# Window attention of a two-layer backbone: one head a step, or two heads a step with features-by-tokens values

### What is the reference?

```python
def window_attention(q, k, v, k_ctx, v_ctx, sink):
    # q (B,L,Hq,Dh); k,v (B,L,Hkv,Dh); k_ctx,v_ctx (B,C,Hkv,Dh); sink (Hq,)
...
    s_loc = jnp.einsum('bnqhgd,bnkhd->bnhgqk', qb, kb).astype(jnp.float32) * scale
    s_ctx = jnp.einsum('bnqhgd,bchd->bnhgqc', qb, k_ctx).astype(jnp.float32) * scale
...
    mask = (jnp.abs(qpos - kpos) <= WINDOW) & (kpos >= 0) & (kpos < L)
    s_loc = jnp.where(mask[None, :, None, None], s_loc, -jnp.inf)
...
    p = jax.nn.softmax(jnp.concatenate([s_loc, s_ctx, s_sink], axis=-1), axis=-1)
...
    o = (jnp.einsum('bnhgqk,bnkhd->bnqhgd', p_loc, vb)
         + jnp.einsum('bnhgqc,bchd->bnqhgd', p_ctx, v_ctx))
    return o.reshape(B, L, ATTN_WIDTH)

def mixer_ab(...):
...
    y = jnp.concatenate([window_attention(q, k, v, kc, vc, sink),
                         spatial_gating(u, g, w_s, b_s)], axis=-1) @ w_out

def reference(...):
    for i in range(DEPTH):
        m = jax.nn.silu(c) @ w_mod[i] + b_mod[i]
        sh1, sc1, g1, sh2, sc2, g2 = [t[:, None, :] for t in jnp.split(m, 6, axis=-1)]
        h = rmsnorm(x, norm_g[i, 0]) * (1.0 + sc1) + sh1
        y = mixer_ab(...) if i % 2 == 0 else hyena(...)
        x = x + g1 * y
        h2 = rmsnorm(x, norm_g[i, 1]) * (1.0 + sc2) + sh2
        x = x + g2 * moe(h2, ...)
    return rmsnorm(x, final_g)
```

### What does the change do?

Attention now takes 16 steps of two heads. The scores of the two heads use the two halves of the partitions, near keys of one beside context keys of the other. VectorE masks and reduces both heads in one instruction each; the probabilities are divided by their sum before they are turned. In the last matmul the values are the weights and the turned probabilities move, so that the result is features by tokens, the two heads on the two halves of the partitions, and is copied straight into the features-major tile. The values of a step are issued after the turning of the next. The gate's half of the mixture is turned ahead of attention, and the rows of the output weights are loaded in the order that suits this layout. Buffers for two heads take twice the room; one of the buffers for turned probabilities lies in the tile of modulation rows.

```diff
@@ -243,7 +243,7 @@
         for n in range(12):
             W_MOD[1].append(add((KD, 512, rows8(w_mod[1], n * 512, 512), 0, 512)))
         for n in range(2):
-            W_OUT[0].append(add((KD, 512, rows8(w_out_ab[0], n * 512, 512), 0, 512)))
+            W_OUT[0].append(add((KD, 512, w_out_ab[0].rearrange("(k p) n -> p k n", p=P)[:, :, n * 512:(n + 1) * 512], 0, 512)))
 
         def add_shared(l):
             W_SH[l] = add((KD, 512, rows8(ws_gate[l], 0, FE), 0, FE), (KD, 512, rows8(ws_up[l], 0, FE), FE, 2 * FE), slot=0)
@@ -276,7 +276,7 @@
         stats = {n: sum(stat_steps[m] for m in NORMS[:i]) for i, n in enumerate(NORMS)}
         make("row_used", "tables_in", "ws_in", "kv_mm", "kv_act", "kv_dve", "q_mm", "q_dve",
              "gu_mm", "gu_act", "qk_tp", "qk_ev", "ws_tp", "ws_ev", "sg_ln", "sg_sq", "sg_ms", "sg_mm", "sg_done",
-             "s_mm", "s_dve", "s_act", "s_max", "p_act", "pt_mm", "pt_out", "o_mm", "o_dve",
+             "s_mm", "s_dve", "s_act", "s_max", "p_act", "p_dve", "sc_mm", "pt_mm", "pt_out", "o_mm", "o_dve",
              "mt_tp", "mt_turned", "yo_mm", "yo_dve")
         for l in range(2):
             make(*[f"{n}_{l}" for n in (
@@ -296,7 +296,7 @@
 
         PICK = A3(52, 2, P)
         MROWS = [A(53, 512), A(55, 512)]
-        MROW1 = A(90, 512)
+        MROW1 = A(78, 512)
         BMOD = [HT[0:1, :, :].rearrange("p k t -> p (k t)"), A(80, 2 * D, 1)]
         MODC = A(112, 2 * D)
         CX = A3(64, NC, D)
@@ -315,9 +315,9 @@
         QT = A3(64, 4, T)
         KT = A3(72, 2, T)
         KCT = A3(76, 2, CTX)
-        SS = [A(80, 640), A(82.5, 640)]
-        PB = [A(85, 640), A(87.5, 640)]
-        PT = [A(56, 640), A(58.5, 640)]
+        SS = [A3(80, 2, 640), A3(85, 2, 640)]
+        PB = [A3(90, 2, 640), A3(95, 2, 640)]
+        PT = [A(56, 1280), MODR[:, 0:1280]]
         WST = A3(92, SG_G, P)
         WSR = A3(96, SG_G, P)
         SGT = MODR[:, 0:2048]
@@ -520,7 +520,7 @@
                                   tmp[m % 2].rearrange("p (j k) -> p j k", k=KD),
                                   rowB.rearrange("p (j k) -> p j k", k=KD), ALU.add).then_inc(sem("h"), 1)
 
-        def pe_turn(pe, src, dst_sem, nt, strided=False, norm=None):
+        def pe_turn(pe, src, dst_sem, nt, norm=None):
 
             for m in range(nt) if isinstance(nt, int) else nt:
                 if norm is not None:
@@ -528,8 +528,7 @@
                 for kk in range(2):
                     for j in range(4):
                         k = 4 * kk + j
-                        s = src[:, m, k:k + 8 * (P - 1) + 1:8] if strided else src[:, m, k * P:(k + 1) * P]
-                        mm = pe.transpose(ps[:, 2 * m + kk, j * P:(j + 1) * P], s, ident)
+                        mm = pe.transpose(ps[:, 2 * m + kk, j * P:(j + 1) * P], src[:, m, k * P:(k + 1) * P], ident)
                     mm.then_inc(sem(dst_sem), 1)
 
         def turned(eng, copy, dst, dst_sem, done, nt, kk, norm=None):
@@ -715,149 +714,205 @@
                                          UG[:, :, cols], ALU.add, ALU.mult).then_inc(sem("sg_done"), 1)
 
 
-        UNITS = [(m, h) for m in range(NT) for h in range(N_Q)]
+        PAIRS = [(m, i) for m in range(NT) for i in range(N_Q // 2)]
 
         def span(m):
             lo, hi = max(m - 1, 0), min(m + 2, NT)
             return lo, hi, (hi - lo) * P
 
+        def pe_mix_turn(pe):
+            pe.wait_ge(sem("sg_done"), SG_G)
+            for m in range(NT):
+                for j in range(4):
+                    mm = pe.transpose(ps[:, 3 + m, j * P:(j + 1) * P], MIX[:, m, ATT_W + j * P:ATT_W + (j + 1) * P], ident)
+                mm.then_inc(sem("mt_tp"), 1)
+
+        def mix_turned(eng, copy, tiles):
+            for m in tiles:
+                eng.wait_ge(sem("mt_tp"), m + 1)
+                copy(HT[:, 4:8, m * P:(m + 1) * P], ps[:, 3 + m, :].rearrange("p (k t) -> p k t", k=4)) \
+                    .then_inc(sem("mt_turned"), 1)
+
         def pe_attention(pe):
-            pe.wait_ge(sem("sg_done"), SG_G)
 
             def scores(u):
-                m, h = UNITS[u]
+                m, i = PAIRS[u]
                 lo, hi, n = span(m)
-                r = slice(HD * (h % 2), HD * (h % 2) + HD)
-                if u >= 2:
-                    pe.wait_ge(sem("s_dve"), u - 1)
-                    pe.wait_ge(sem("s_act"), u - 1)
-                qT = QT[r, h // 2, m * P:(m + 1) * P]
-                pe.matmul(ps[:, 2 * (u % 2), 0:n], qT, KT[r, h // 4, lo * P:hi * P], start=True, stop=True)
-                pe.matmul(ps[:, 2 * (u % 2) + 1, 0:CTX], qT, KCT[r, h // 4, :], start=True, stop=True) \
-                    .then_inc(sem("s_mm"), 1)
+                if u:
+                    pe.wait_ge(sem("s_dve"), u)
+                    pe.wait_ge(sem("s_act"), u)
+                half = [slice(0, HD), slice(HD, 2 * HD)]
+
+                def with_ctx(a):
+                    return pe.matmul(ps[:, 2, a * CTX:(a + 1) * CTX], QT[half[a], i, m * P:(m + 1) * P],
+                                     KCT[half[a], i // 2, :], start=True, stop=True)
+
+                def with_near(a):
+                    return pe.matmul(ps[:, a, 0:n], QT[half[a], i, m * P:(m + 1) * P],
+                                     KT[half[a], i // 2, lo * P:hi * P], start=True, stop=True)
+                with_ctx(1).then_inc(sem("sc_mm"), 1)
+                with_near(0)
+                pe.wait_ge(sem("sc_mm"), u + 1)
+                with_ctx(0).then_inc(sem("s_mm"), 1)
+                with_near(1).then_inc(sem("s_mm"), 1)
 
             def turn(u):
-                m, h = UNITS[u]
-                n = span(m)[2] // P + NC
-                pe.wait_ge(sem("p_act"), u + 1)
+                n = span(PAIRS[u][0])[2] // P + NC
+                pe.wait_ge(sem("p_dve"), 2 * u + 2)
                 if u:
                     pe.wait_ge(sem("pt_out"), 2 * u)
-                for b in range(n):
-                    mm = pe.transpose(ps[:, 4 + b // 4, (b % 4) * P:(b % 4 + 1) * P], PB[u % 2][:, b * P:(b + 1) * P], ident)
+                else:
+                    pe.wait_ge(sem("mt_turned"), NT)
+                for x in range(2 * n):
+                    mm = pe.transpose(ps[:, 3 + x // 4, (x % 4) * P:(x % 4 + 1) * P],
+                                      PB[u % 2][:, x // n, (x % n) * P:(x % n + 1) * P], ident)
                 mm.then_inc(sem("pt_mm"), 1)
 
             def values(u):
-                m, h = UNITS[u]
+                m, i = PAIRS[u]
                 lo, hi, n = span(m)
-                g = slice(HD * (h // 4), HD * (h // 4) + HD)
+                g = slice(HD * (i // 2), HD * (i // 2) + HD)
                 pe.wait_ge(sem("pt_out"), 2 * u + 2)
                 if u:
                     pe.wait_ge(sem("o_dve"), u)
                 nb = n // P + NC
                 for b in range(nb):
                     vb = V[:, lo + b, g] if b < hi - lo else VC[:, b - (hi - lo), g]
-                    mm = pe.matmul(ps[:, 6, 0:HD], PT[u % 2][:, b * P:(b + 1) * P], vb,
-                                   start=b == 0, stop=b == nb - 1)
+                    for a in range(2):
+                        x = a * nb + b
+                        mm = pe.matmul(ps[HD * a:HD * a + HD, 6, 0:P], vb, PT[u % 2][:, x * P:(x + 1) * P],
+                                       start=b == 0, stop=b == nb - 1)
                 mm.then_inc(sem("o_mm"), 1)
 
             scores(0)
-            for u in range(len(UNITS)):
-                if u + 1 < len(UNITS):
+            for u in range(len(PAIRS)):
+                if u + 1 < len(PAIRS):
                     scores(u + 1)
-                pe_mod_1(pe, 2 * u)
+                pe_mod_1(pe, 4 * u)
+                pe_mod_1(pe, 4 * u + 1)
                 turn(u)
-                pe_mod_1(pe, 2 * u + 1)
-                values(u)
+                pe_mod_1(pe, 4 * u + 2)
+                if u:
+                    values(u - 1)
+                pe_mod_1(pe, 4 * u + 3)
+            values(len(PAIRS) - 1)
 
         def act_attention(act):
             act.wait_ge(sem("tables_in"), 48)
 
             def scale_ctx(u):
-                n = span(UNITS[u][0])[2]
-                act.wait_ge(sem("s_mm"), u + 1)
+                n = span(PAIRS[u][0])[2]
+                act.wait_ge(sem("s_mm"), 2 * u + 2)
                 if u >= 2:
-                    act.wait_ge(sem("p_act"), u - 1)
-                act.activation(SS[u % 2][:, n:n + CTX], ps[:, 2 * (u % 2) + 1, 0:CTX], ACT.Copy, scale=HD ** -0.5) \
-                    .then_inc(sem("s_act"), 1)
+                    act.wait_ge(sem("p_act"), 2 * u - 2)
+                act.activation(SS[u % 2][:, :, n:n + CTX], ps[:, 2, :].rearrange("p (a t) -> p a t", a=2), ACT.Copy,
+                               scale=HD ** -0.5).then_inc(sem("s_act"), 1)
 
             def exps(u):
-                m, h = UNITS[u]
-                n = span(m)[2] + CTX
+                n = span(PAIRS[u][0])[2] + CTX
                 act.wait_ge(sem("s_max"), u + 1)
```

(113 more changed lines are left out.)

### What did one profiled run look like?

The page is one execution under the profiler, slowest core; times in us unless marked ns, Lnnn a source line. Parts: engine busy times, 40 slices in busy tenths (PEclk is TensorE's granted clock), DMA queues, the critical chain, the costliest instruction groups (busy, mean ns, idle before and its releaser), DMA issues.

```text
span 2393.0 us, 25113 instructions
## 1 busy us (share of the span) xinstructions
PE 2171.6 (91%) x9506; PEld 975.8 (41%) x9506; DVE 845.3 (35%) x1419; ACT 424.3 (18%) x844; POOL 218.0 (9%) x197
## 2 busy tenths in 40 slices
PE   5898888989999999996789999999798999999976
PEld 1444445444233334342345445454432333433432
DVE  2424433453211111111668668664522111111106
ACT  2103332111111111111022211111011111111111
POOL 0000000001111111110001000000011111111100
PEclk8999876989999999998899999999899999999988
DMA  9623432048999999997831111022489999999976
GB/s 364 222 98 122 141 125 101 23 175 333 406 413 407 412 413 411 362 411 292 287 107 49 49 35 31 18 90 92 181 315 399 412 416 416 411 407 375 411 271 238
DMA packets 151852, 612.54 MB, mean 256 GB/s; under 512 B 20123, under 2 KB 41747, under 8 KB 102196
## 3 DMA queue, kind: packets, MB, share of 16 engines
q1 hardware_dynamic: 125240, 543.82, 58.2%
q0 software_dynamic: 26496, 67.15, 7.2%
HBM read 585.71 MB, written 54.55 MB: 268 GB/s over the span
## 4 chain that ended last, share of the span: by engine, by line
PE 69%; DMA 18%; DVE 8%; issue 3%; SPq 2%; ACT 1%; POOL 0%; DVEq 0%; POOLq 0%; ACTq 0%; PEldq 0%
PE ps L1309 21%; DMA arena<-in_w_up 11%; PE ps L1328 9%; PE ps L1767 5%; PE ps L869 4%; PE ps L566 3%; PE ps L1819 3%; PE ps L1300 3%; PE ps L1840 2%; PE ps L1576 2%; PE ps L759 2%; PE ps L407 2%; DMA modulation_rows<-in_w_up 2%; PE ps L1261 1%; DMA features_major<-expert_rows 1%
## 5 line engine op out<-in xcount | busy, mean ns | idle before, releaser
L1309 PE MATMUL ps<-arena 128*32 128x512 f32 (+2 forms) x2528 | 641.5, 611 | 43.2 <-DMA arena<-in_w_up 30.7
L1309 PEld LDWEIGHTS ps<-arena 128*32 128x32 f32 (+2 forms) x2528 | 209.6, 135 | 373.5 <-issue 370.9
L1328 PE MATMUL ps<-arena 128*32 128x512 f32 (+2 forms) x1696 | 334.2, 596 | 1.2 <-DVE arena L1438 1.2
L1432 DVE TENSOR_TENSOR arena<-arena,ps 128x256 f32<-128x256 f32 x92 | 56.5, 614 | 675.2 <-ACT arena L1378 675.2
L1309 PE MATMUL ps<-modulation_rows,arena 128*32 128x512 f32 (+2 forms) x864 | 244.3, 599 | 5.2 <-DMA arena<-in_w_up 5.1
L1476 POOL DMA_INDIRECT arena<-h_rows,arena x92 | 93.6, 1017 | 1319.9 <-DVEq L1201 680.5
L1328 PEld LDWEIGHTS ps<-arena 128*32 128x32 f32 (+2 forms) x1696 | 105.5, 129 | 164.4 <-issue 162.8
L1767 PE MATMUL ps<-features_major,arena 128*128 128x512 f32 x384 | 167.8, 593 | 0.0
L1438 DVE COPY arena<-ps 128x512 f32<-128x512 f32 x92 | 63.6, 691 | 269.8 <-PE ps L1328 269.8
L1378 ACT ACTIVATE arena<-ps 128x256 f32<-128x256 f32 x92 | 35.3, 383 | 672.3 <-PE ps L1309 672.3
L1481 POOL DMA_INDIRECT expert_rows<-arena x92 | 96.8, 1052 | 352.1 <-DVE arena L1438 347.5
(11 more groups left out here) (307 smaller groups left out, 2159.0 us busy)
## 6 DMA issues: line engine op xcount, KB each, us to landing
arena<-in_w_down SPq DMA_DIRECT2D x128, 1024.0 KB, 13.8
arena<-in_w_gate SPq DMA_DIRECT2D x96, 1024.0 KB, 10.1
arena<-in_w_up SPq DMA_DIRECT2D x96, 1024.0 KB, 14.1
arena<-in_w_mod SPq DMA_DIRECT2D x24, 2048.0 KB, 10.0
modulation_rows<-in_w_gate SPq DMA_DIRECT2D x32, 1024.0 KB, 12.7
modulation_rows<-in_w_up SPq DMA_DIRECT2D x32, 1024.0 KB, 18.2
features_major<-expert_rows SPq DMA_DIRECT2D x44, 512.0 KB, 5.0
arena<-in_w_in_c SPq DMA_DIRECT2D x12, 1024.0 KB, 5.3
```

The source lines that it names most:

```text
L1309: mm = pe.matmul(ps[lo:hi, 2 + p, :].rearrange("p (h f) -> p h f", h=2), EXT[p][:, k, lo:hi], WGU[s][:, :, k, :], start=k == 0, stop=k == ...
L1328: mm = pe.matmul(ps[lo:hi, 5 + h, :], EAT[p][:, k, lo:hi], WD[s][:, k, h * 512:(h + 1) * 512], start=k == 0, stop=k == 1)
```

### What were the times without the change?

| what | value |
|---|---|
| median of 3 runs | 2400.55 us (2378.17 to 2407.9) |
| profiled execution | 2394.78 us, span 2393.0 us |
| TensorE busy, whole span | 2171.6 us (91%) |
| VectorE, ScalarE busy, whole span | 845.3 us (35%), 424.3 us (18%) |
| mean granted TensorE clock | 0.937 |
| attention, first score to last division | 214.3 us to 407.9 us |
| turning of the token-major tile | 407.9 us to 413.9 us |
| exponential of 128x640 (ScalarE) | 0.82 us |
| modulation matmuls of layer 1 within attention | 31.6 us and 19.9 us busy |

### What was expected?

TensorE was taken to set attention's pace, at a mix of its two clock levels. Terms -28 - 12 - 13 - 4 + 8 = -49 gave 2352 us, 8 times in 10 within 2320 to 2386.

### Did it help?

The edit saved 2.6% of the run time.

The changed kernel takes 2323.8 us (median of 4 runs, 2320.74 to 2326.11) against 2389.45 us for the kernel before beside it. The ratio is 0.9736, with a 95% interval of 0.9681 to 0.9792. The profiled execution has a span of 2324.3 us at a mean granted clock of 0.954, where it was 2393.0 us at 0.937.

A forecast was written before the change was run, and what follows sets the result against it.

The forecast's parts named there:

- attention's gain would carry through to the end: Whole kernel: everything behind attention starts on its end, so the forecast 49 us gain reaches the total.
- the turning at the end: End of attention: 6.1 us of turning moves ahead, 16 tiles instead of 32, overlapping poorly there; -4 us.
- hidden waits: Attention's values: they waited 18.8 us, mostly for copies of the turned probabilities; staggering hides most of that, -13 us.
- chain of VectorE and ScalarE: Attention steps: serial masks, reductions, exponentials, divisions, copies take 6.4 or 7.8 us, 16 steps about 115 us; +8 us.
- the mix of high and low clock would stay: Layer 0 attention: clock between 0.98 and 0.59; TensorE still binds in low stretches, the chain in high ones.
- at full clock throughout about -75 us: Attention: the gain if TensorE kept full clock throughout, against only -10 us at the low level throughout.
- the 6.5 us that the forecast gave for full clock: Attention: TensorE's need per step of two heads at full clock, against 11 to 12 us at the low level.
- Scores of two heads at once: Attention's scores, 56.5 us: two heads at once on the two row halves should about halve that, -28 us.
- Values with weights and moving side swapped: Attention's values, 46.9 us: values as weights, half as wide, two heads on separate columns, take off a quarter, -12 us.
- The way to slower: Attention: no row overlap, no narrow-load gain, low clock from added waits; 16 steps of 13.5 us, near 2420 us; slower 0.04.

### Why the forecast held, and where its steps missed

The forecast was 2352 us, 49 us less than the median then known, with a range of 2320 to 2386 us. Measured were 2323.8 us, 65.6 us less than the kernel before beside it, near the range's lower end. The direction was right, and so was that attention's gain would carry through to the end. The sum was too small, because the largest term was left at nothing. That it still came within the range is in part luck, since two errors of opposite sign met. Paired scores, swapped values and the turning at the end were put at 44 us, and with both forms of matmul taken back attention lost 22.9 us. All the rest was put at 5 us (13 for hidden waits, less 8 for the chain of VectorE and ScalarE), and the kernel with the rest alone was 50.7 us faster in attention than before.

**The main cause is TensorE's clock.** In the kernel before, attention took 200.9 us at a mean granted clock of 0.75; the changed kernel took 127.3 us at 0.95. With the scores of the kernel before contracted over all 128 rows instead of 64, and nothing else changed in number, length or order of instructions, the clock stood at 1.00 and attention took 152.3 us. So 48.6 us were there to be had by the clock alone, against 73.6 us that the change gained. The changed kernel doesn't need the new forms of matmul for its clock. With pairing and the new form of the values both undone, but two heads a step kept and the values of a step still issued behind the turning of the next (the staggering), the clock was 0.94 and attention 150.2 us. With the staggering undone and the rest kept, the clock was 0.75 and attention 197.6 us, but that order also has 16 waits for a division, of up to 4.4 us. In the kernel before TensorE never waited longer than 1.3 us.

**The step that failed: that the mix of high and low clock would stay.** The forecast took every term from rows at the mixed clock and offered "at full clock throughout about -75 us" as a bound, not as a likely case. Low stretches in which TensorE still sets the pace were taken to remain. The runs showed instead a clock of 0.95 and 102.8 us of TensorE's work, 6.4 us a step, close to the 6.5 us that the forecast gave for full clock; attention's gain of 73.6 us is close to that bound. The trace of the kernel before had a sign: from 312 to 320 us TensorE was busy without a break and still at 0.50 of its clock. The Trainium skill, in TensorE: Matmul & The Clock Gate, section "HAM oscillation — how this bites in real kernels", explains falls of the clock by waits between bursts of matmuls. By that rule the unstaggered order should fall back, and it did, with TensorE idle for 62.7 us of 197.1 in waits of up to 4.4 us. The four falls that are left in the changed kernel each stand at or behind a wait of 2.0 to 2.8 us. But the clock of the kernel before was low with no wait over 1.3 us, and there the rows point to the scores: with nearly the same idle time (22.9 and 24.3 us) the clock was 0.75 with scores on half of the rows and 1.00 with scores on all of them. The share of idle time alone doesn't order the runs either: with only the pairing taken back TensorE idled for 18.2 of 134.4 us, a larger share than before the change (22.9 of 200.5 us), with scores on half of the rows as before, and its clock was 0.96. Filled rows are one remedy, two heads a step in staggered order another; by what the second one works isn't shown.

**Scores of two heads at once, -28 us forecast.** The halves do overlap, as forecast: matmuls of both start at the same 280.77 us. But with the pairing alone taken back attention grew by 7.6 us. TensorE was busy for 13.4 us more at the upper clock, and 5.8 us of that fell into idle time. The term was mis-sized because it halved 56.5 us read at the mixed clock (with all rows filled and the clock at 1.00 the scores of the kernel before took 43.2 us), and took every microsecond of TensorE as one off the end. The Trainium skill, in TensorE: Matmul & The Clock Gate, section "Part 3: Packing small matmuls — row/col tiling", says that matmuls on separate parts of the array run at the same time; the trace agrees, with starts 0.01 us apart or less.

**Values with weights and moving side swapped, -12 us, and the turning at the end, -4 us.** Both together, taken back, cost 12.1 us. TensorE's busy time for the values was cut more than forecast, from 37.3 to about 20 us at nearly the same clock (the forecast took off a quarter), but part of that became idle time. The estimate of 16 us was close.

**The hidden waits, -13 us.** The waits ahead of the values went from 18.8 to 0.9 us, somewhat more than forecast. They were given back in full: TensorE idles for 24.0 us in the changed kernel where it idled for 22.9 us, above all 13.9 us ahead of the modulation matmuls, whose single bank of PSUM is emptied by VectorE only behind mask and maximum of its step. The forecast did not look for that wait, and each of the four falls of the clock in the changed kernel stands at or behind one of this kind.

**The serial chain of VectorE and ScalarE, 6.4 and 7.8 us a step, +8 us.** The mean length of a step came close. The masks of the eight steps with five key blocks start 8.1 us apart on average (252.06 to 317.12 us), the first four with four blocks 6.8 us (224.77 to 252.06 us). But it isn't this chain alone that sets the pace. Single steps of five blocks took from 6.75 us (276.16 to 282.91) to 10.36 us (282.91 to 293.27), and the second of these holds a wait for the modulation's bank:

```profile
276.16 0.96 DVE L854 SCALAR_TENSOR_TENSOR arena<-ps,arena 128x768 f32<-128x768 f32 x1 [0.46 <-PE ps L751]
282.91 0.95 DVE L854 SCALAR_TENSOR_TENSOR arena<-ps,arena 128x768 f32<-128x768 f32 x1
293.27 0.96 DVE L854 SCALAR_TENSOR_TENSOR arena<-ps,arena 128x768 f32<-128x768 f32 x1 [1.31 <-PE ps L751]
```

The chain of work that ended last passes from engine to engine: five lines of TensorE make up 46.1% of attention in it, four of VectorE 27.8%:

```profile
by line: PE ps L407 19.7%; DVE small_columns L858 12.9%; PE ps L747 9.6%; issue 8.9%; PE ps L783 8.7%; DVE arena L854 7.8%; ACT arena L819 7.1%; PE ps L767 4.7%; DVE arena L472 4.5%; PE ps L751 3.4%; DVE arena L876 2.6%; DVE small_columns L
```

In the kernel before TensorE's lines were over 80%. So in the changed kernel TensorE, busy for 102.8 of 126.8 us, shares the pace with the others.

**The way to slower** (no overlap, no gain from narrow weights, clock low throughout) did not come. With overlap and narrow weights both taken away, attention was still 50.7 us faster than before.

In sum, from 200.9 us: two heads a step in staggered order bring 50.7 us, of which 8.5 us are less idle time and 42.2 us are less busy time of the same forms of matmul, mostly the clock (at a clock of 1.00 the old order kept TensorE busy for 127.5 us, this one at 0.94 for 135.3 us); the paired scores and the swapped values bring 22.9 us more. The parts don't stand alone: without the staggering all of them together bring 3.3 us.

What stays open: by what two heads a step in staggered order raise the clock, and which of the two, the halved number of steps or the order within them, does it. The unstaggered run keeps two heads a step and changes the order, but it adds its own long waits for the division, and so doesn't part them; one head a step but staggered was not run. Open too is whether the scores held the clock down by their half-filled rows or by something that goes with them, such as the change from half the array to the whole and back: the run that filled the rows changed both. Each stretch of attention is from one profiled execution; the repeated totals have the same order but for the unstaggered kernel, which gained 3.3 us in attention and in total came out at 1.0050 of the kernel before (interval 1.0019 to 1.0081), and for the smaller differences their intervals overlap.

### What carries over to other kernels?

Before adding up what a change takes off TensorE, look at the granted clock of that stretch beside its busy time: a stretch that is busy and slow can win more from the clock than from fewer matmuls, and the clock can be priced by itself with a kernel whose narrow matmuls are filled up and otherwise left alone. Put the next step's work between a result and its use on every engine, and follow the single PSUM bank of any side job through the new order: here the saved wait came back there, and the clock fell at it or just behind it. Pairing halves of the array pays only in as far as TensorE sets the pace.

### What did the runs show of the hardware?

- TensorE ran at 0.50 of its clock while busy for 8.00 of 8 us. Filling the other 64 rows of the score matmuls, with no change in their order, took the mean clock of the stretch from 0.75 to 1.00.
- In attention of the changed kernel the clock fell four times, each time at or behind a wait of 2.0 to 2.8 us. In that of the kernel before no wait was longer than 1.3 us, and its mean clock was 0.75.
- Widening 12 one-column matmuls to 128 columns moved it from 0.75 to 0.80 in the one execution profiled.
- At the upper clock ten float32 products of 128 moving columns with 64 columns of weights, two at a time on separate halves, took 1.31 us (20 instructions); as 64 moving columns with 128 columns of weights, five products took 1.33 us (10 instructions).
